# Attention with heads side by side in TensorE's rows, a router by replaced maxima, and a tenth expert slot

## The edit

- Index scores: the key features are copied to four row groups, head 4c+r is computed in rows 32r to 32r+31, and four heads stand one after the other. The index weights come with the key product (40 output rows instead of 32) and are transposed twice.
- Scores: a tile is one head with both halves of the queries, and two heads alternate between rows 0 to 63 and 64 to 127.
- The weights are divided by their sums before they are transposed (`weighted`); D's two maps are combined before that (`combined`), so that D has two transposed tiles in place of four. C's values give a transposed output, two heads side by side in the output's partitions, so that C's outputs are no longer transposed.
- The order of the steps is new, and the output products stand among D's last steps.
- Router: the two experts by one maximum-of-8 and one replacement; the gate row in two halves, around the rank products.
- A tenth slot of 2 MB, loads by halves for two units of each ring's second round, and one more early load. Its room: the work buffer grows by 3584 columns, and the scratch for software DMA (which carries the 96 loads of `ada_w`, in the first block) is set to 2048.

```diff
-                pe.matmul(b[0:32, 0:S], w[:, k, 256:288], hT[:, k, :], start=(k == 0), stop=(k == DT - 1))
-            for t in range(TT):
-                for k in range(DT):
-                    last = pe.matmul(b[:, S + 8 * t:S + 8 * t + 8], hT[:, k, t * P:t * P + P], w[:, k, 288:296], start=(k == 0), stop=(k == DT - 1))
+                last = pe.matmul(b[0:40, 0:S], w[:, k, 256:296], hT[:, k, :], start=(k == 0), stop=(k == DT - 1))
...
+            def index_weights():
...
+                    last = pe.transpose(b[:, 8 * t:8 * t + 8], wixT[:, t * P:t * P + P], ident[0:8, 0:8])
...
-                    last = pe.matmul(b[:, S * t:S * t + S], qiT[0:32, h, t * P:t * P + P], kiT[0:32, :], start=True, stop=True)
+            def relevance(c):
...
+                    for r in range(4):
+                        rows = slice(32 * r, 32 * r + 32)
+                        last = pe.matmul(job2("rel%d" % (4 * c + r))[:, S * t:S * t + S], qiT[rows, c, t * P:t * P + P], kiT[rows, :], start=True, stop=True)
...
             def scores2(g):
...
+                        for e in range(2):
+                            rows = slice(64 * e, 64 * e + 64)
+                            last = pe.matmul(B(4 + 2 * pair + e)[:, t * S:t * S + S], src[rows, c, t * P:t * P + P], src[rows, 4 + c, :], start=True, stop=True)
...
             def p_transposes2(g):
-                for i in range(4):
-                    pe.wait_ge(s2["exp_done"], 4 * g + i + 1)
+                for n, i in enumerate(TURNED[g]):
+                    pe.wait_ge(s2["weighted"], 2 * turned_before(g, n + 1))
...
+            def values_c(g):
...
+                            p = pT4[:, h, :].rearrange("p (t k n) -> p k t n", t=TT, k=TT)[:, kt]
+                            last = pe.matmul(b[64 * e:64 * e + 64, pair * S:pair * S + S].rearrange("p (t n) -> p t n", t=TT),
+                                             vcd[:, 0, kt, 64 * (4 * g + h):64 * (4 * g + h) + 64], p, start=(kt == 0), stop=(kt == TT - 1))
+            def values_d(g):
...
+                            last = pe.matmul(b[:, t * S + pair * P:t * S + pair * P + P], pT4[:, 2 * pair, (2 * t + kt) * P:(2 * t + kt) * P + P],
+                                             vcd[:, 1, kt, P * h:P * h + P], start=(kt == 0), stop=(kt == TT - 1))
...
+            projection("kc1", 2)
+            drained2("rel7")
             scores2(0)
+            projection("vc0", 3)
+            projection("vc1", 3)
+            p_transposes2(0)
...
+            projection("vd1", 6)
+            scores2(3)
+            values_d(2)
+            drained2("oc1")
+            out_c(ROW0)
+            p_transposes2(3)
+            out_c(ROW1[:1])
+            values_d(3)
             mixed(0)
+            pe.wait_ge(s2["cd_ready"], 2)
+            out_c(ROW1[1:])
+            drained2("cm0")
+            out_d(ROW0 + ROW1[:1], 0, 2)
             mixed(1)
+            out_d(ROW1[1:], 0, 2)
+            drained2("cm1")
+            out_d(ROW0 + ROW1, 2, 4)
...
+            def combined(g):
...
+                    dve.wait_ge(s2["exp_done"], 4 * g + i + 2)
+                    do(dve.reciprocal(rsum[:, :, i:i + 2], esum[:, :, i:i + 2]))
...
+                        do(dve.tensor_scalar(part(i + 1, t), part(i + 1, t), nlam[:, t, i:i + 1], None, ALU.mult))
...
+                        dve.scalar_tensor_tensor(part(i, t), part(i, t), rsum[:, t, i:i + 1], part(i + 1, t), ALU.mult, ALU.add).then_inc(s2["weighted"], 1)
...
-                gate_row_b45(i)
+                gate_row_b45(i, 0)
...
-                pe.wait_ge(s2["gate_row_drained"], i + 1)
+                gate_row_b45(i, 1)
...
-                first_hot(oh1[:, :, :], fm[:, :, :], v1, NE, m)
+                for t in range(TT):
+                    do(dve.max(best[:, t, :], fm[:, t, :]))
...
+                    do(dve.match_replace(oh2[:, t, :], two8[:, t, :], fm[:, t, :], -3e38))
+                wait()
+                do(dve.tensor_tensor(sel_e[:, :, :], oh2[:, :, :], fm[:, :, :], ALU.not_equal))
...
-        RING_OF = ((1, 2, 3, 4, 6, 5, 0, 8), (6, 1, 2, 4, 5, 7, 3, 0, 8))
+        RING_OF = ((9, 1, 2, 3, 4, 6, 5, 0, 8), (6, 9, 1, 2, 4, 5, 7, 3, 0, 8))
...
-        WORK = 17024
+        WORK = 20608
...
-    nc = bacc.Bacc("TRN2", target_bir_lowering=False, num_devices=1)
+    nc = bacc.Bacc("TRN2", target_bir_lowering=False, num_devices=1, dynamic_dma_scratch_size=2048)
```

More of the change, by code:

```diff
@@ L86 @@
 AB_JOBS = ((0, 0), (1, 0), (0, 1), (1, 1), (2, 0), (2, 1), (3, 0), (3, 1), (4, 0), (4, 1))
-OWN_BANK = {"ln_mu": 4, "ln_var": 5, "gate1a": 6, "gate1b": 7, "cm2": 4, "cm3": 5}
+OWN_BANK = {"ln_mu": 4, "ln_var": 5, "cm0": 6, "cm1": 7} | {"rel%d" % h: 4 + h % 4 for h in range(8)}
+OD_BANK = (3, 5)
+TURNED = ((0, 1, 2, 3), (0, 1, 2, 3), (0, 2), (0, 2))
 COLS_OF_CD = [(1536, 296), (0, 512), (512, 512), (1024, 512), (1832, 512), (2344, 512), (2856, 512)]
@@ L140, with turned_before @@
 CAUSAL = [[(h, 0, (0,)) for h in range(4)], [(0, 1, (0, 1)), (1, 1, (0, 1))], [(2, 1, (0, 1)), (3, 1, (0, 1))]]
-FULL = [[(0, t, (0, 1)), (1, t, (0, 1))] if i == 0 else [(2, t, (0, 1)), (3, t, (0, 1))] for t in range(2) for i in range(2)]
+def turned_before(g, n=0):
+    return sum(len(x) for x in TURNED[:g]) + n
 ABANK = [4, 5, 6, 3]
@@ L441, in first_and_second_block @@
         WIDE = 12 * WIDE_QUADS
[L442 removed]
+        NARROW = tuple(RING_OF[0][(WIDE + x) % 9] for x in range(9) if RING_OF[0][(WIDE + x) % 9] != 8)
         def slot_of(i, j):
             if i == 0 and j >= WIDE:
[L446 removed]
+                return NARROW[(j - WIDE) % 8]
             return RING_OF[i][j % len(RING_OF[i])]
@@ L459, in rows_of, with halved, loads_of @@
             return parts[k // n].rearrange("p (k n) -> p k n", k=n)[:, k % n, :]
+        def halved(i, j):
+            return len(RING_OF[i]) <= j < len(RING_OF[i]) + 2
+        def loads_of(i, j):
+            return len(SLOT[slot_of(i, j)]) + halved(i, j)
+        LOADS = [[sum(loads_of(i, j) for j in range(UNITS) if slot_of(i, j) == z) for z in range(len(SLOT))] for i in range(L2)]
         def unit_landed(i, j, q, n0):
             z = slot_of(i, j)
-            nth = sum(slot_of(i, x) == z for x in range(j + 1))
-            runs = USES[0][z] * q + nth if i == 0 else USES[0][z] * n0 + USES[1][z] * q + nth
-            return landedM[z], 16 * len(SLOT[z]) * runs
+            upto = sum(loads_of(i, x) for x in range(j + 1) if slot_of(i, x) == z)
+            return landedM[z], 16 * (LOADS[0][z] * q + upto if i == 0 else LOADS[0][z] * n0 + LOADS[1][z] * q + upto)
         def half_of(i, j):
@@ L608, in moe_load, with moe_half, moe_units @@
                     sp.dma_start(part.rearrange("p (k n) -> p k n", k=n), moe_w[kind][i, e][:, n * h:n * h + n, :]).then_inc(landedM[slot_of(i, j)], 16)
-            def moe_units(i, pairs, j0, biased=None):
-                for j in range(j0, UNITS):
+            def moe_half(i, j, h):
+                kind, e = j % 6 // 2, 2 * (j // 6) + j % 2
+                n = 2 if kind == 2 else 4
+                half = SLOT[slot_of(i, j)][0].rearrange("p (k n) -> p k n", k=2 * n)[:, n * h:n * h + n, :]
+                sp.dma_start(half, moe_w[kind][i, e][:, n * h:n * h + n, :]).then_inc(landedM[slot_of(i, j)], 16)
+            def moe_units(i, turn, j0, biased=None):
+                pairs = turn * PAIRS
+                for j in range(j0, UNITS):
+                    if halved(i, j):
+                        if j == len(RING_OF[i]):
+                            sp.wait_ge(sM["half_used"], turn + 1)
+                            stand(sp, s["passed"])
+                            for x in (j, j + 1):
+                                moe_half(i, x, 0)
+                            sp.wait_ge(sM["g_filled"], pairs + 2)
+                            stand(sp, s["passed"])
+                            for x in (j, j + 1):
+                                moe_half(i, x, 1)
+                        continue
                     if j >= len(RING_OF[i]):
@@ L1270, in hidden @@
                             last = product(b, x, unit + 2 * c, k, DT, 0)
+                            if unit == 0 and c == 0 and k == DT // 2 - 1:
+                                last.then_inc(m["half_used"], 1)
                         last.then_inc(m[name], 1)
@@ L1353, in moe, with gate_row_b45 @@
                 return n
-            def gate_row_b45(i):
+            def gate_row_b45(i, b):
                 pe.wait_ge(s2["diag_ready"], 2 * i + 2)
-                for b in range(2):
-                    for d in range(4):
-                        last = pe.matmul(B(6 + b)[:, d * P:d * P + P], ones[:, :], dg_m[:, 4 * b + d, :], start=True, stop=True)
+                for d in range(4):
+                    last = pe.matmul(B(6 + b)[:, d * P:d * P + P], ones[:, :], dg_m[:, 4 * b + d, :], start=True, stop=True)
                 last.then_inc(s2["gate_row_filled"], 1)
@@ L1404, in scores2 @@
             def scores2(g):
[L1406 to L1413, removed]
```

(163 more changed lines are left out.)

264 lines of the change are left out of this document (108 added, 156 removed).

## What the kernel has to compute

```python
# attention (layer 1)
q_c, k_c, v_c, q_idx, k_idx, w_idx, q_d, k_d, v_d = split_cols(h @ w_in, CD_SIZES)
# C: 8 heads of 64; a query sees only its topk = 64 keys
rel = jnp.einsum('bqhd,bsd->bqhs', take(q_idx), k_idx)               # 8 index heads of 32
score = jnp.einsum('bqhs,bqh->bqs', jax.nn.relu(rel), take(w_idx)) * scale_idx
_, sel = lax.top_k(jnp.where(causal, score, -jnp.inf), topk)
p_c = softmax(q_c . k_sel * scale_c + bias_c);  out_c = p_c . v_sel
# D: 4 heads, two softmax maps each, values 128 wide
attn = softmax_map(take(q1), k1) - lam * softmax_map(take(q2), k2)
out_d = jnp.einsum('bhqs,bshd->bqhd', attn, v_d)
out_d = rmsnorm(out_d, diff_norm_g) * (1 - lambda_init)
y = jnp.concatenate([out_c, out_d], axis=-1) @ w_out
# mixture: the best of 4 groups, its 2 best of 8 experts, gate from both softmaxes
y_e = (silu(x_e @ w_gate[e]) * (x_e @ w_up[e])) @ w_down[e]
```

## Where the time went without the edit

| | us |
|---|---|
| time, median of 3 runs (lowest to highest) | 2013.97 (2012.5 to 2014.22) |
| span of the profiled execution | 2011.5 |
| its own device time | not recorded apart from the span |
| TensorE busy | 1958.3 (97%) |
| VectorE busy | 1026.8 (51%) |
| ScalarE busy | 375.6 (19%) |
| DMA | 593.14 MB, mean 295 GB/s |
| chain that ended last, TensorE's share | 87% |

### Profiler output for the unedited kernel

One profiled execution on the slowest core, in us unless ns is written; L12 is line 12 of the kernel. 1 busy time (PEld: TensorE's weight loads), 2 busy tenths in 40 slices (PEclk: granted clock), 3 DMA queues, 4 the chain that ended last, 5 costly groups with the idle time before them and its releaser, 6 DMA issues.

```text
span 2011.5 us, 21703 instructions
## 1 busy us (share of the span) xinstructions
PE 1958.3 (97%) x8110; PEld 1084.0 (54%) x8110; DVE 1026.8 (51%) x1940; ACT 375.6 (19%) x783; POOL 122.8 (6%) x217
## 2 busy tenths in 40 slices
PE   8999999999999999899999999989999999999997
PEld 5557666545776658454444434447865444344442
DVE  3356875445597669686668796743444111011102
ACT  2421001033110000131111111112332211111111
POOL 1121210011121100000000000000000000000000
PEclk9999999999999999899999999999999999999999
DMA  7437876334587751669999999973254999999995
GB/s 264 154 126 256 303 288 251 132 126 167 204 285 287 279 209 43 254 265 408 426 428 427 427 426 427 427 294 126 84 196 173 408 428 427 426 427 427 425 428 235
DMA packets 113351, 593.14 MB, mean 295 GB/s; under 512 B 17767, under 2 KB 22374, under 8 KB 85990
## 3 DMA queue, kind: packets, MB, share of 16 engines
q1 hardware_dynamic: 99430, 541.48, 67.0%
q0 software_dynamic: 13824, 50.34, 7.1%
HBM read 590.74 MB, written 1.05 MB: 294 GB/s over the span
## 4 chain that ended last, share of the span: by engine, by line
PE 87%; DVE 7%; issue 2%; DMA 1%; POOL 1%; ACT 1%; DVEq 0%; SPq 0%; POOLq 0%; ACTq 0%
PE bank L1251 28%; PE bank L897 11%; PE bank L910 10%; PE bank L1124 7%; PE bank L829 6%; PE bank L1226 5%; PE bank L1242 4%; DVE work L2689 3%; PE bank L1034 3%; PE bank L1144 3%; PE bank L943 1%; PE bank L1394 1%; DMA ring<-in_moe_w_up 1%; PE bank L1234 1%; POOL rstd L749 1%
## 5 line engine op out<-in xcount | busy, mean ns | idle before, releaser
L1251 PE MATMUL bank<-ring,work 128*64 128x512 f32 x2240 | 632.7, 593 | 1.5 <-DMA ring<-in_moe_w_up 1.5
L1251 PEld LDWEIGHTS bank<-ring,work 128*64 128x64 f32 x2240 | 202.1, 137 | 311.5 <-issue 311.4
L2689 DVE SCALAR_TENSOR_TENSOR work<-work 128x512 f32<-128x512 f32 x384 | 262.0, 746 | 6.7 <-DVE work L2687 5.3
L897 PE MATMUL bank<-hT,ring 128*128 128x256 f32 x1024 | 225.1, 379 | 0.7 <-ACT hT L1551 0.7
L897 PEld LDWEIGHTS bank<-hT,ring 128*128 128x128 f32 x1024 | 194.4, 190 | 36.9 <-issue 11.7
L2699 DVE SCALAR_TENSOR_TENSOR work<-work,bank 128x512 f32<-128x512 f32 x32 | 22.0, 687 | 355.1 <-ACT work L1756 355.1
L1251 PE MATMUL bank<-seventh,work 128*64 128x512 f32 x384 | 169.1, 593 | 0.0
L1251 PE MATMUL bank<-work 128*64 128x512 f32 x312 | 140.3, 594 | 0.0
L1124 PE MATMUL bank<-hT,ring 128*128 128x256 f32 x608 | 137.9, 389 | 0.6 <-ACT hT L1666 0.6
L829 PE MATMUL bank<-ring,hT 128*128 128x512 f32 (+1 forms) x320 | 135.0, 579 | 0.0
L1124 PEld LDWEIGHTS bank<-hT,ring 128*128 128x128 f32 x608 | 117.9, 195 | 19.7 <-issue 3.2
(11 more groups left out here) (408 smaller groups left out, 2096.8 us busy)
## 6 DMA issues: line engine op xcount, KB each, us to landing
ring<-in_moe_w_gate SPq DMA_DIRECT2D x51, 2048.0 KB, 16.5
ring<-in_moe_w_down SPq DMA_DIRECT2D x44, 2048.0 KB, 19.8
ring<-in_moe_w_up SPq DMA_DIRECT2D x43, 2048.0 KB, 18.7
ring<-in_w_down SPq DMA_DIRECT2D x16, 2048.0 KB, 11.7
ring<-in_w_up SPq DMA_DIRECT2D x16, 2048.0 KB, 10.6
xn<-in_ada_w POOLq DMA_DIRECT2D x48, 512.0 KB, 6.4
work<-in_ada_w POOLq DMA_DIRECT2D x48, 512.0 KB, 7.4
ring<-in_w_in SPq DMA_DIRECT2D x10, 2048.0 KB, 8.1
```

The costliest lines, as they stand in the source:

```text
L897: last = pe.matmul(b[:, (c % 2) * S:(c % 2) * S + S], w[:, k, c * P:c * P + P], hT[:, k, :], start=(k == 0), stop=(k == DT - 1))
L1251: last = pe.matmul(b[h, :], x[:, k, h], rows_of(i, j + e, k)[:, c0:c0 + 512], start=(k == 0), stop=(k == kk - 1))
L2689: mo.do(dve.scalar_tensor_tensor(fl(bias[:, h]), mask_b, rbt[:, bass.ds(12 * bk + h, 1)], fl(bias[:, h]), ALU.mult, ALU.add))
```

## Measured

New time over old: 0.9832, so faster.

| | before | after |
|---|---|---|
| time, median (us) | 2014.1 | 1979.72 |
| lowest to highest of 4 runs | 2012.5 to 2014.91 | 1976.63 to 1982.25 |
| span of the profiled execution | 2011.5 | 1978.4 |
| time of the profiled execution | not listed apart | 1980.16 |
| TensorE busy | 1958.3 (97%) | 1929.5 (98%) |

The ratio is 0.9832, 95% interval 0.9818 to 0.9846: 34.4 us less by the medians. TensorE's busy time fell by 28.8 us and VectorE's rose by 1.1 us.

A forecast was written before the change was run, and what follows sets the result against it. TensorE was taken to bound the kernel where the change acts, the attention stretch; 23 us of work taken away + 8 idle time - 4 new waits + 1 router, gate row and slot = 28 us less, so 1986 us, range 1977 to 1998.

The forecast's parts named there:

- Work taken away: In the attention stretch: TensorE work removed from index-weight products, relevance, scores, values and transposes, 23 us saved in sum.
- the products for the index weights: In the attention: separate index-weight products (3.67 us) become two transposes of about 0.4 us, 3.3 us saved.
- relevance: In the attention: eight heads took 4 x 1.92 us on 32 rows; four neighbours in different row groups save 4 us.
- scores on two row halves in turn: In the attention: four score calls took 4 x 3.65 us on 64 rows; two heads alternating row halves save 6 us.
- halved values: In the attention: values take about 3.6 us a call; paired outputs and D's maps combined first save about 7 us.
- fewer transposes: In the attention: halved D transposes and no transposes of C's output save about 3 us.
- The two overlap terms: In the attention: neighbours in different row groups overlap, as in the first block; 4 us from relevance, 6 from scores.
- Idle time for the norm: After the last value product: TensorE waits 8 us on VectorE and GpSimd; output products now fill it, 8 us saved.
- New waits: In the attention: top-64 search followed earlier by its consumer, weighting or combining ahead of transposes; 4 us of waits added.
- Router, gate row and slot: Around the expert stage: shorter VectorE router chain, halved gate row and the slot save 1 us.
- The rival: First block: smaller scratch makes 96 ada_w loads wait, VectorE behind them; 40 us or more back, about 2030; slower 0.04.

## Review

### Why the prediction was right, and where its terms were off

The prediction said 1986 us, 28 us less, in a range of 1977 to 1998; the kernel took 1979.72. Direction and main mechanism were right, and the size was too small by 6 us.

**The main cause.** The attention stretch is TensorE's: it was busy for 180 of 184 us there. With the attention alone put back, the kernel took 2006.39 us, so that the rewritten attention is worth 26.7 of the 34.4 us. Its largest part is the overlap of row groups: with the same instructions all in one row group the kernel took 1992.45 us, 12.7 us more, of which the products' own time is 11.9 in the trace (a call of scores 3.65 us for 1.93, four heads of index scores 3.6 for 1.1). The rest is work left out, read from the traces and not tried one by one: the index-weight products (3.67 us to 0.16), the values (12.7 us on the chain to 7.5) and transposes (9.0 us to 6.1).

**Work taken away: predicted 23 us, undersized.** Term by term: the products for the index weights, replaced by two small transposes, 3.3, measured 3.5; relevance (the products for the index scores), now on four row groups, 4, measured 7.68 to 2.19, 5.5; scores on two row halves in turn 6, measured 14.6 to 7.7, 6.9; halved values 7, measured 7.0 with the part that had stood in the gap below (14.5 to 7.5), and 5.2 on the chain; fewer transposes 3, measured 2.9. The two overlap terms are the undersized ones. They were scaled from products of the first block whose row half changes only every second product (16 records end in 1.68 us where they would take 2.7 one by one). Strict alternation gives more: 1.93 us for 3.65, almost half, and with four groups 1.11.

**Idle time for the norm: predicted 8 us, the step that failed.** The prediction read the distance between the last value product on the chain, over at 1500.11, and the transpose at 1508.23 as idle. The chain shows one path, not what an engine does meanwhile. TensorE in the kernel before, in that stretch, as window and as timeline (start us, us, engine, line; L1441 values, L1133 the gate row, L1459 transposes):

```profile
1500.10:1508.30 8.20, 4.29 (x37) 3.87 (x37) 5.98 (x27) 1.88 (x3) 2.42 (x4) 0.99 0.45 156
```

```profile
1498.15 3.73 PE L1441 MATMUL bank<-work 128*128 128x128 f32 x32
1501.72 1.95 PE L1133 MATMUL bank<-work,ones 128*128 128x128 f32 x16
1504.90 0.66 PE L1459 MATMUL bank<-ident,xn 128*128 128x128 f32 x4 [1.24 <-DVE xn L2859]
1508.23 1.12 PE L1459 MATMUL bank<-ident,xn 128*128 128x128 f32 x4 [2.67 <-DVE xn L2859]
```

It was busy for 4.29 of 8.20 us, and idle for 3.9. The second half of the values and the gate row stood there, and the change has to put them elsewhere; a part of the values was counted twice, as work saved and as idle time filled. Where the last steps were put back in their old order, the whole kernel took 1980.62 us, no clear difference from the 1979.72 of the kernel after. In its trace 3.9 us of waiting came back and VectorE's update behind the output product cost 1.65 us less, so the old order costs 2.2 us there, far from 8.

**New waits: predicted 4 us, measured 1.5.** The prediction feared them where weights are divided or combined ahead of their transposes, and behind the top-64 search. The transposes of the weights waited for VectorE 0.4 us in all, none of it on the chain; the two projections behind relevance waited 0.7 us each for ScalarE.

**Router, gate row and slot: predicted 1 us, measured 7.6.** With the router alone changed the kernel took 2007.61 us, 5.4 less by the ratio; with the loads alone 2014.06, no change. At about full clock the second router is only 1.2 us shorter; the same for both would be 2.4 us. The other 3 us are the clock: the 11 runs with the router alone were granted 0.9907 on average and the 21 of the kernel before 0.9892, which by an estimate is 3 us. One place where it shows in the traces is the gather behind the second router, granted 0.55 of full speed and 6.77 us long before, 1.00 and 3.83 us with the router alone. The likely reason is that the second half of the gate row now stands in TensorE's stop ahead of that gather: the stop is 1.11 us and not 2.16, and the gather took 3.83 us in all six kernels with the new router and 6.63 and 6.77 in the two with the old one. No run moved the gate row by itself, so this is not shown. The prediction had no term for the clock.

**What was given back.** Behind the attention the kernel after is slower than the one before. D's last output products run for both rows in two passes, so row 0 is complete only 3.4 us ahead of the end, and VectorE works on it past the last product. The chain of the kernel after:

```profile
1485.46 1.24 DVE work L2123
...
1486.72 1.24 DVE xres L2125
...
1492.05 1.16 PE bank L1141 x8
...
1493.35 6.41 PE bank L1232 x32
...
1501.62 4.76 PE bank L1238 x8
...
1509.47 3.83 PE bank L1273 x32
```

and the same steps of the kernel before, logit products, the products behind the gate row, gather:

```profile
1527.04 3.70 PE bank L1193 x32
...
1532.61 3.44 PE bank L1199 x8
...
1539.50 6.77 PE bank L1234 x32
```

TensorE ends the products at 1488.9 and its next transposes start at 1492.05, and the router's products then take 6.41 and 4.76 us where they took 3.70 and 3.44. From the last output product's end to the gather's end it is 24.4 us after and 22.0 before: 2.4 us lost.

**The sum.** The terms as measured are 25.8 us of work taken away, 3.9 of idle time filled, 1.5 of new waits, 7.6 for router and loads, and 2.4 given back behind the attention: 33.4, where 34.4 was measured. They come partly from single traces and partly from medians, so this agreement is rough. The forecast came as near as it did because its errors cancel in part: idle time was taken 4.1 us too high and the 2.4 given back were not foreseen, while work, waits and router were taken 2.8, 2.5 and 6.6 us too unfavourably. That part of its nearness is luck.

**The rival.** The smaller scratch for software DMA could have made the loads of the first block wait. It did not show: the 96 loads landed in a median of 6.4 and 7.4 us by target before and 6.0 and 7.6 after, VectorE waited for them for 19.9 us before and 20.6 after, TensorE's busy time in the windows of the first 800 us agrees within 0.1 us in each, and with the loads and the small scratch alone the time stayed (ratio 1.0003, 0.9994 to 1.0012). No row stood behind the 40 us that the prediction gave it.

The tenth slot takes 1.9 us off the first expert stage in the trace, and the median does not move: the runs with the loads alone were granted 0.9879 on average where the kernel before had 0.9892, which by the same estimate is 2.5 us lost again. Open: why the loads move the granted clock.

### What to carry to other kernels

Where TensorE bounds a stage and its products use 32 or 64 rows, put neighbours in different row groups and issue them in alternation: the kernel took 12.7 us less with the same instructions. Before an idle gap is priced from the chain, look at the engine's own timeline in it, since work off the chain may already stand there. When the gap is filled by splitting the last products into passes, ask what the old order had been hiding of the consumer behind them. And when edits are worth a few microseconds, read the granted clock of every run beside its time: here it moved by as much as the work did.

### What the runs showed of the hardware

- Row groups with float32: 16 matmul records of 256 columns took 3.65 us in one group, 1.93 us alternating between two groups of 64 rows, 1.11 us between four of 32. Alternating between outputs in partitions 0 to 63 and 64 to 127, 16 took 1.88 us, and with the halves in turn 2.79.
- Near TensorE's stops around a router lies, in most traces, a stretch at the lower of its two clock levels, and it hits different work. Before, the gather behind the second router was granted 0.55 (6.77 us for 3.83), behind an idle time of 2.16 us, and the router ran at full speed. After, the idle time is 1.08 us, the gather was granted 1.00 and the router 0.62. At the first router an idle time of 1.26 to 1.42 us was followed by a gather of 3.83 us in four kernels and of 5.46 in two, so the length of the stop alone does not decide it. Window of the kernel before:

```profile
1539.50:1546.30 6.80, 6.80 (x34) 6.68 (x36) 2.24 (x10) 1.50 (x4) 0.00 (x0) 0.55 0.01 2
```

  and of the kernel after:

```profile
1493.00:1506.50 13.50, 13.50 (x56) 10.71 (x55) 6.85 (x36) 8.28 (x16) 0.90 (x3) 0.62 0.60 231
```

- From router to the gather's end the same code took 16.5 to 21.3 us by where the low clock fell: 16.5 at the first router with the last steps in the old order, 19.9 at the first and 21.3 at the second router of the kernel after. Changes of a few microseconds near such a point need timed runs, not two traces.
- Runs of one kernel differ by the clock too: of 21 runs of the kernel before, the five under 2011 us were granted 0.991 or 0.992, the other 16, at 2012.3 to 2015.6 us, 0.987 to 0.990.
